# Moving one weight split on ScalarE behind the first half of each unit

## The chip, the cores and the metric

The kernel runs on one core of one Trainium2 chip. Its metric is the device time of one execution in microseconds (us). TensorE does the matrix products, VectorE (DVE in the profile) and ScalarE (ACT) the elementwise work, GpSimd (POOL) a little of it, and SyncE (SP) issues most loads. The engines run side by side and meet only at semaphores.

## The reference

The program computes two transformer blocks on 512 tokens of 1024 features. The change lies in the expert layer of the first block, cut here to what matters:

```
s_top, i_top = top_k(s, 16)                    # per token, head and half: 16 keys
best, pos    = top_k(sums of pairs, 16)        # 16 experts per token and head
g            = softmax(best)
a            = gelu(einsum('thkd,td->thk', expert_u[ib], xb))
w            = g * a
out          = einsum('thk,thkd->td', w, expert_v[ib])
```

There are 16384 experts, 8 heads and 16 experts per head. The kernel does not gather rows of `expert_u`. It multiplies all of `expert_u` with all tokens, builds a dense table of the gate weights (expert by token, zero where an expert was not chosen), multiplies the two, and then multiplies by all of `expert_v`.

## The kernel before

Each product is made three times over. A float32 weight chunk (128 x 2048) is split in a high part `wH`, which ScalarE copies with rounding (`split_hi`, line 296), and a low part `wL = stage - wH`, which VectorE subtracts (`split_lo`, line 301). TensorE then adds three products into one PSUM tile (`three`, lines 331, 334 and 335): high weights by low data, low by high, high by high.

A chunk passes through a pipeline: SyncE loads it into one of two staging buffers (line 285), ScalarE writes `wH` (four slots), VectorE writes `wL`, and TensorE waits for that (`chunk`). The load of chunk k waits until chunk k-2 is split.

The first half of the expert layer walks through 64 units, one chunk of `expert_u` (256 experts) each. A unit has two halves m = 0 and 1: 24 products into one PSUM bank (`tile`), which ScalarE turns to gelu values (`unit_gelu`, line 690). After both halves ScalarE issues the store of the 256 x 512 result (`unit_store`, line 695).

In units 20 to 51, which are 32, the dense gate table is built alongside. This is done in 128 groups of four tokens, four groups per unit, here called a, b, c and d. For each group VectorE makes two one-hot tables and scales one of them (`hits`: lines 1222, 1224, 1226). TensorE multiplies them, four matmuls per group (`spread_four`, line 1708), and ScalarE copies the product from PSUM (`spread_copy`, line 703). Every second unit ScalarE also issues a store of the gathered table (line 708).

The orders are written out by hand and each engine keeps its own:

- TensorE: half 0, groups a and b, half 1, groups c and d.
- VectorE: hits a, hits b, `split_lo` of the chunk two units ahead, hits c, hits d. Hits may run up to four groups ahead of TensorE, since there are four pairs of tables.
- ScalarE: `split_hi` of the chunk two units ahead, gelu of half 0, copies a and b, gelu of half 1, copies c and d, stores.

VectorE's order stands in these lines, which the change leaves as they are:

```
for g in range(4):
    hits(4 * q + g, first=q == 0)
    if g == 1:
        split_lo(dve, C_PEER + W_FIRST + 2 + q)
```

The waits of a group on TensorE are for its hits and for the copy of the group four before:

```
pe.wait_ge(s_w["hits"], g0 + 1 + 16 * i)
if not first:
    pe.wait_ge(s_w["copied"], g0 - 3 + 16 * i)
```

Of the kernel before, what the change touches and what calls it, by code (L numbers as in the profile page):

```python
# [42 lines left out]
CHUNK, STAGES, SLOTS = 2048, 2, 4  # L43
# [3 lines left out]
C_UQ, C_UKV, C_OUT, C_QUERY, C_PEER = 10, 11, 12, 16, 24  # L47
# [26 lines left out]
W_FIRST = 20  # L74
# [19 lines left out]
def build(nc, A, O):  # L94
    out = O.get("out")
    with ExitStack() as ctx:
# [190 lines left out]
        def landed(k, i=0, per=0):  # L287

            return 16 * (k // STAGES + 1) + i * (16 * per // STAGES)

        def split_hi(act, k, n=CHUNK, i=0, per=0):

            act.wait_ge(ld_stage[k % STAGES], landed(k, i, per))
            if k >= SLOTS:
                act.wait_ge(w_begun, k - SLOTS + 2 + i * per)
            act.activation(wH[k % SLOTS][:, 0:n], stage[k % STAGES][:, 0:n], ACT.Copy).then_inc(w_hi, 1)  # L296
# [210 lines left out]
        def _(act):  # L507
# [177 lines left out]
            def unit_gelu(s0, m, i=0):  # L685

                act.wait_ge(s_u["a"], 2 * s0 + m + 1 + 8 * i)
                if m == 0 and s0 >= 2:
                    act.wait_ge(s_u[f"st{s0 % 2}"], 16 * (s0 // 2) + 32 * i)
                act.activation(ga[s0 % 2][:, m, :], ps[:, 2 * (s0 % 2) + m, :], ACT.Gelu).then_inc(s_u["gelu"], 1)  # L690

            def unit_store(s0, i=0):

                act.wait_ge(s_u["gelu"], 2 * s0 + 2 + 8 * i)
                act.dma_start(gd[s0 + 4 * i], ga[s0 % 2][:, :, :]).then_inc(s_u[f"st{s0 % 2}"], 16)

            def spread_copy(g0, i=0):

                par = (g0 // (TB // 4)) % 2
                if g0 % (TB // 4) == 0:  # L700
                    act.wait_ge(s_w[f"st{par}"], 16 * i)
                act.wait_ge(s_w["prod"], g0 + 1 + 16 * i)
                act.activation(wst[par][:, :, 4 * (g0 % (TB // 4)):4 * (g0 % (TB // 4)) + 4],
                               ps[:, 4 + g0 % 4, :].rearrange("p (t i) -> p i t", t=4),
                               ACT.Copy).then_inc(s_w["copied"], 1)
                if g0 % (TB // 4) == TB // 4 - 1:
                    act.wait_ge(s_w["copied"], g0 + 1 + 16 * i)
                    act.dma_start(wd[g0 // (TB // 4) + 2 * i], wst[par][:, :, :]).then_inc(s_w[f"st{par}"], 16)
# [14 lines left out]
                        gate_exp(tt)  # L723
            with act.Fori(0, (W_END - W_FIRST) // 4) as i:
                for q in range(4):
                    split_hi(act, C_PEER + W_FIRST + 2 + q, CHUNK, i, 4)
                    for m in range(2):
                        unit_gelu(W_FIRST + q, m, i)
                        for g in range(2):
                            spread_copy(4 * q + 2 * m + g, i)  # L730
                    unit_store(W_FIRST + q, i)
            with act.Fori(0, (PEER_STEPS - W_END) // 4) as i:
                for q in range(4):
# [1291 lines left out]
```

## Time and profile before

| what | value |
|---|---|
| median of 3 runs | 3494.82 us (3490.74 to 3495.03) |
| profiled execution, its own time | 3490.74 us |
| its span, first to last instruction | 3489.0 us |
| TensorE matmul busy | 3124.5 us, 90% |
| VectorE busy | 2121.8 us, 61% |
| ScalarE busy | 1027.5 us, 29% |
| chain that ended last | PE 84%, DVE 12% |
| mean granted TensorE clock | 0.937 |

The span is what the trace covers; the device time lies 1.74 us above it. Busy shares are means over stages that are limited by different engines, so the stage that the change touches has to be read by itself. The granted clock is given as a share of 2.4 GHz: 1.00 is the upper level and 0.50 the lower (1.2 GHz), and a value between them is a mean over time.

### The profile page before, as it was taken

The numbers are of one execution on the slowest core, as the hardware profiler recorded it, in microseconds if no ns is written. First come the engines' busy times: TensorE is split into PE (matmuls) and PEld (weight loads), VectorE is DVE, ScalarE is ACT, GpSimd is POOL, SyncE is SP. The second block draws the span as 40 slices with busy tenths as digits, with TensorE's granted clock in tenths as the row PEclk, the third lists the DMA queues.
The fourth block names the chain that finished last, engine by engine and source line by source line (L and its number), as shares of the span: only waits on it lengthen the run. The fifth ranks groups of instructions, "written<-read, shape, count | busy, mean of one in ns | idle before, by whom it ended". The sixth has DMA issues, their size and how long they took to land.

```text
span 3489.0 us, 38219 instructions
## 1 busy us (share of the span) xinstructions
PE 3124.5 (90%) x13704; PEld 2431.4 (70%) x13704; DVE 2121.8 (61%) x3298; ACT 1027.5 (29%) x1294; POOL 90.0 (3%) x46
## 2 busy tenths in 40 slices
PE   3987688999999999999999999389997987589997
PEld 2743356888888888788888887268885763368885
DVE  5466848975666662244444443767777567757776
ACT  3200434333333333222222222122223235222222
POOL 0000000000000000000000000310001000110000
PEclk8975899999999999999999999699998998699998
DMA  4233012343444444555555552112231210012231
GB/s 186 86 121 114 28 36 75 122 145 144 176 181 181 179 181 161 193 192 189 190 189 189 190 190 91 54 61 90 97 101 56 84 61 1 24 54 97 90 102 55
DMA packets 130788, 414.77 MB, mean 119 GB/s; under 512 B 7696, under 2 KB 73616, under 8 KB 98448
## 3 DMA queue, kind: packets, MB, share of 16 engines
q1 hardware_dynamic: 118032, 344.45, 28.7%
q10 hardware_dynamic: 12672, 69.21, 5.0%
q8 instruction: 51, 0.84, 0.1%
q14 instruction: 33, 0.27, 0.0%
HBM read 344.42 MB, written 69.21 MB: 119 GB/s over the span
## 4 chain that ended last, share of the span: by engine, by line
PE 84%; DVE 12%; ACT 1%; issue 1%; POOL 1%; DMA 1%; SPq 0%; POOLq 0%; DVEq 0%; ACTq 0%
PE ps L331 24%; PE ps L334 24%; PE ps L335 24%; PE ps L1708 3%; PE ps L1474 2%; PE ps L1577 1%; PE ps L1562 1%; DVE sb_stats L1394 1%; DVE sb_scr L876 1%; PE ps L1870 1%; DVE sb_dv L1405 1%; POOL sb_hL L1442 1%; PE ps L1650 1%; DVE sb_wbuf L365 1%; DVE sb_wL L301 1%
## 5 line engine op out<-in xcount | busy, mean ns | idle before, releaser
L331 PE MATMUL ps<-sb_hL,sb_wH 128*128 128x512 f32 x2256 | 912.0, 404 | 144.2 <-POOL sb_hL L373 40.7
L301 DVE TENSOR_TENSOR sb_wL<-sb_stage,sb_wH 128x2048 fp32r<-128x2048 f32 (+2 forms) x257 | 540.0, 2102 | 753.5 <-ACT sb_wH L296 753.0
L335 PE MATMUL ps<-sb_hH,sb_wH 128*128 128x512 f32 x2256 | 888.0, 394 | 0.0
L334 PE MATMUL ps<-sb_hH,sb_wL 128*128 128x512 f32 x2256 | 886.9, 393 | 0.0
L331 PEld LDWEIGHTS ps<-sb_hL,sb_wH 128*128 128x128 f32 x2256 | 429.0, 190 | 258.2 <-issue 109.8
L296 ACT ACTIVATE sb_wH<-sb_stage 128x2048 fp32r<-128x2048 f32 (+2 forms) x257 | 447.4, 1758 | 396.2 <-PE ps L331 343.4
L334 PEld LDWEIGHTS ps<-sb_hH,sb_wL 128*128 128x128 f32 x2256 | 429.9, 191 | 91.2 <-issue 5.6
L335 PEld LDWEIGHTS ps<-sb_hH,sb_wH 128*128 128x128 f32 x2256 | 428.3, 190 | 93.5
L331 PE MATMUL ps<-sb_waL,sb_wH 128*128 128x512 f32 x1024 | 402.1, 393 | 8.3 <-issue 8.3
L334 PE MATMUL ps<-sb_waH,sb_wL 128*128 128x512 f32 x1024 | 403.9, 394 | 0.0
L335 PE MATMUL ps<-sb_waH,sb_wH 128*128 128x512 f32 x1024 | 397.8, 388 | 0.0
L1299 DVE TENSOR_TENSOR sb_xT<-sb_xT,ps 128x512 f32<-128x512 f32 x352 | 230.9, 685 | 64.3 <-PE ps L335 64.3
L331 PEld LDWEIGHTS ps<-sb_waL,sb_wH 128*128 128x128 f32 x1024 | 192.6, 188 | 53.8 <-issue 8.7
L335 PEld LDWEIGHTS ps<-sb_waH,sb_wH 128*128 128x128 f32 x1024 | 192.5, 188 | 43.1
L334 PEld LDWEIGHTS ps<-sb_waH,sb_wL 128*128 128x128 f32 x1024 | 192.9, 188 | 38.3
L690 ACT ACTIVATE sb_ga<-ps 128x512 f32<-128x512 f32 x128 | 76.8, 600 | 447.2 <-PE ps L335 447.2
L781 ACT ACTIVATE sb_gel<-sb_gcv 128x512 f32<-128x512 f32 x44 | 27.9, 634 | 500.1 <-DVE sb_gcv L1323 500.1
L331 PE MATMUL ps<-sb_faL,sb_wH 128*128 128x512 f32 x352 | 140.5, 399 | 11.8 <-issue 11.8
L335 PE MATMUL ps<-sb_faH,sb_wH 128*128 128x512 f32 x352 | 139.1, 395 | 0.0
L334 PE MATMUL ps<-sb_faH,sb_wL 128*128 128x512 f32 x352 | 138.4, 393 | 0.0
L747 ACT ACTIVATE sb_waH<-sb_scr 128x512 fp32r<-128x512 f32 x128 | 74.3, 627 | 202.5 <-DVE sb_scr L1255 188.3
L1708 PEld LDWEIGHTS ps<-sb_scr 128*128 128x128 f32 x1024 | 124.1, 191 | 4.9
(285 smaller groups left out, 3206.4 us busy)
## 6 DMA issues: line engine op xcount, KB each, us to landing
sb_stage<-u_l SPq DMA_DIRECT2D x64, 1024.0 KB, 5.0
sb_stage<-v_l SPq DMA_DIRECT2D x64, 1024.0 KB, 6.9
sb_stage<-up_l SPq DMA_DIRECT2D x44, 1024.0 KB, 4.8
g_scratch<-sb_ga ACTq DMA_DIRECT2D x64, 512.0 KB, 2.7
w_scratch<-sb_wst ACTq DMA_DIRECT2D x16, 2048.0 KB, 6.3
sb_wg<-w_scratch SPq DMA_DIRECT2D x32, 1024.0 KB, 7.2
sb_scr<-g_scratch SPq DMA_DIRECT2D x64, 512.0 KB, 3.4
sb_stage<-down_l SPq DMA_DIRECT2D x44, 512.0 KB, 3.5
```

The costliest lines, as they stand in the source:

```text
L296: act.activation(wH[k % SLOTS][:, 0:n], stage[k % STAGES][:, 0:n], ACT.Copy).then_inc(w_hi, 1)
L301: dve.tensor_tensor(wL[k % SLOTS][:, 0:n], stage[k % STAGES][:, 0:n], wH[k % SLOTS][:, 0:n], ALU.subtract).then_inc(w_split, 1)
L331: m = pe.matmul(dst, lh, rl, start=first, stop=False)
L334: pe.matmul(dst, ll, rh, start=False, stop=False)
L335: return pe.matmul(dst, lh, rh, start=False, stop=last)
L365: chained(eng.tensor_tensor(buf[r % 2][:, :, e:width - e], a[:, :, e - l:width - e - l], a[:, :, e + rt:width - e + rt], ALU.add))
L690: act.activation(ga[s0 % 2][:, m, :], ps[:, 2 * (s0 % 2) + m, :], ACT.Gelu).then_inc(s_u["gelu"], 1)
L747: act.activation(waH[s0 % 2][m][:, :], wa[m], ACT.Copy).then_inc(s_e["hi"], 1)
L876: dve.reciprocal(scr[:, 4, :], var).then_inc(rec_done, 1)
L1299: dve.tensor_tensor(xT[:, d, :], xT[:, d, :], ps[:, 4 + d % 4, :], ALU.add).then_inc(s["added"], 1)
L1474: pe.matmul(ps[:, norm_bank(name), :], tab[:, ONES, :], scr[:, k % 2, :], start=k == 0, stop=k == nkt - 1).then_inc(s["sum"], 1)
L1708: m = pe.matmul(ps[:, 4 + g0 % 4, q * P:(q + 1) * P], oneJ[g0 % 4][:, q, :], oneI[g0 % 4][:, q, :], start=True, stop=True)
```

## The change

On ScalarE, in the loop over units 20 to 51, `split_hi` of the chunk two units ahead moves from the start of the unit to a place behind the gelu of half 0 and the copies of groups a and b. It is the same instruction on the same data. Nothing else in the program changes. The same edit holds for all 32 units, as the loop runs eight times over four.

```diff
             with act.Fori(0, (W_END - W_FIRST) // 4) as i:
                 for q in range(4):
-                    split_hi(act, C_PEER + W_FIRST + 2 + q, CHUNK, i, 4)
                     for m in range(2):
                         unit_gelu(W_FIRST + q, m, i)
                         for g in range(2):
                             spread_copy(4 * q + 2 * m + g, i)
+                        if m == 0:
+                            split_hi(act, C_PEER + W_FIRST + 2 + q, CHUNK, i, 4)
                     unit_store(W_FIRST + q, i)
```

ScalarE at the start of the loop over units 20 to 51, in the kernel before (`sb_wH` and `sb_stage` are the split, `sb_ga` the gelu, `sb_wst` the copy of a group; REGISTER_ALU rows compute semaphore values, ISA rows wait):

```order
L295 ISA [waits ld_stage0]
L296 ACTIVATE sb_wH<-sb_stage 128x2048 [waits w_begun]
L687 ISA
L689 REGISTER_ALU [waits units_a]
L690 ACTIVATE sb_ga<-ps 128x512 [waits units_st0]
L701 REGISTER_ALU
L702 REGISTER_ALU [waits wbuild_st0]
L703 ACTIVATE sb_wst<-ps 128x128x4 [waits wbuild_prod]
```

The same place in the changed kernel:

```order
L689 ISA [waits units_a]
L690 ACTIVATE sb_ga<-ps 128x512 [waits units_st0]
L701 REGISTER_ALU
L702 REGISTER_ALU [waits wbuild_st0]
L703 ACTIVATE sb_wst<-ps 128x128x4 [waits wbuild_prod]
L702 REGISTER_ALU
L703 ACTIVATE sb_wst<-ps 128x128x4 [waits wbuild_prod]
L293 REGISTER_ALU
L295 ISA [waits ld_stage0]
L296 ACTIVATE sb_wH<-sb_stage 128x2048 [waits w_begun]
```

The split now stands behind one wait for TensorE's half 0 and two waits for its products of groups a and b (`wbuild_prod`).

VectorE in the same loop of the changed kernel, from the last step of hits b to the first of hits c; its order is that of before, and its lines are one higher:

```order
L1227 TENSOR_TENSOR sb_scr<-sb_scr,sb_fromsel 128x512
L300 ISA
L301 TENSOR_TENSOR sb_wL<-sb_stage,sb_wH 128x2048 [waits w_hi]
L1220 REGISTER_ALU
L1223 ISA [waits wbuild_prod]
L1223 TENSOR_TENSOR sb_scr<-sb_tab,sb_fromsel 128x512
```

`w_hi` is what ScalarE's `split_hi` raises. Nothing moved on this engine; hits c and d stand behind the `split_lo` that waits for the moved instruction.

## Rows read from the trace of the kernel before

**Rows 1.** The page's first section: busy us, share of the span, instructions.
```profile
PE 3124.5 (90%) x13704; PEld 2431.4 (70%) x13704; DVE 2121.8 (61%) x3298; ACT 1027.5 (29%) x1294; POOL 90.0 (3%) x46
```
**Rows 2.** Busy time by stretch: us, PE, PEld, DVE, ACT, POOL, clock, DMA share, GB/s.
```profile
860.00:1340.00 480.00, 480.00 (x2630) 415.50 (x2629) 303.90 (x413) 180.73 (x229) 0.00 (x0) 1.00 0.48 180
```
**Rows 3.** Chain that ended last, in time: start us, us, what; units 20 to 51.
```profile
868.02 1.78 PE ps L1708 x16
...
1325.40 1.78 PE ps L1708 x16
```
**Rows 4.** Groups by line, 862 to 1327 us: busy us, mean ns, idle before.
```profile
L1708 PE MATMUL ps<-sb_scr 128*128 128x128 f32 x1024 | 124.5, 275 | 0.0
...
L301 DVE TENSOR_TENSOR sb_wL<-sb_stage,sb_wH 128x2048 fp32r<-128x2048 f32 x32 | 73.4, 2293 | 159.6 <-ACT sb_wH L296 159.6
L296 ACT ACTIVATE sb_wH<-sb_stage 128x2048 fp32r<-128x2048 f32 x32 | 61.4, 1919 | 22.4 <-issue 21.5 <-ACT sb_ga L690 0.6
```
**Rows 5.** Timeline of TensorE's weight loads: start us, us, engine, line, operation.
```profile
1007.47 0.19 PEld L331 LDWEIGHTS ps<-sb_hL,sb_wH 128*128 128x128 f32 x1
...
1012.84 1.98 PEld L1708 LDWEIGHTS ps<-sb_scr 128*128 128x128 f32 x16
...
1020.10 1.98 PEld L1708 LDWEIGHTS ps<-sb_scr 128*128 128x128 f32 x16
...
1021.99 0.19 PEld L331 LDWEIGHTS ps<-sb_hL,sb_wH 128*128 128x128 f32 x1
```
**Rows 6.** Timeline of ScalarE over one unit and the next, columns as in rows 5.
```profile
1009.71 1.92 ACT L296 ACTIVATE sb_wH<-sb_stage 128x2048 fp32r<-128x2048 f32 x1 [1.32 <-issue]
1013.34 0.60 ACT L690 ACTIVATE sb_ga<-ps 128x512 f32<-128x512 f32 x1 [1.71 <-PE ps L335]
1014.15 0.60 ACT L703 ACTIVATE sb_wst<-ps 128x512 f32<-128x512 f32 x1 [0.21 <-PE ps L1708]
1015.04 0.60 ACT L703 ACTIVATE sb_wst<-ps 128x512 f32<-128x512 f32 x1 [0.29 <-PE ps L1708]
...
1022.30 0.60 ACT L703 ACTIVATE sb_wst<-ps 128x512 f32<-128x512 f32 x1 [0.29 <-PE ps L1708]
...
1022.92 1.92 ACT L296 ACTIVATE sb_wH<-sb_stage 128x2048 fp32r<-128x2048 f32 x1
...
1029.56 0.60 ACT L703 ACTIVATE sb_wst<-ps 128x512 f32<-128x512 f32 x1 [0.29 <-PE ps L1708]
```
**Rows 7.** Timeline of VectorE over the same unit, columns as in rows 5.
```profile
1004.67 0.68 DVE L1226 TENSOR_TENSOR sb_scr<-sb_scr,sb_fromsel 128x512 f32<-128x512 f32 x1
1011.66 2.29 DVE L301 TENSOR_TENSOR sb_wL<-sb_stage,sb_wH 128x2048 fp32r<-128x2048 f32 x1 [6.31 <-ACT sb_wH L296]
1013.87 0.69 DVE L1222 TENSOR_TENSOR sb_scr<-sb_tab,sb_fromsel 128x512 f32<-128x512 f32 x1
...
1015.07 0.69 DVE L1226 TENSOR_TENSOR sb_scr<-sb_scr,sb_fromsel 128x512 f32<-128x512 f32 x1
...
1016.88 0.69 DVE L1226 TENSOR_TENSOR sb_scr<-sb_scr,sb_fromsel 128x512 f32<-128x512 f32 x1
...
1020.49 0.69 DVE L1226 TENSOR_TENSOR sb_scr<-sb_scr,sb_fromsel 128x512 f32<-128x512 f32 x1
```
**Rows 8.** Timeline in the second block's attention: TensorE released by VectorE.
```profile
2963.17 0.75 DVE L1388 SCALAR_TENSOR_TENSOR sb_scr<-sb_scr,sb_stats 128x512 f32<-128x512 f32 x1
2963.97 0.71 PEld L1859 LDWEIGHTS ps<-sb_tab,sb_scr 128*128 128x128 f32 x4 [1.35 <-DVE sb_scr L1388]
```
**Rows 9.** The page's DMA issues: count, KB each, us from issue to landing.
```profile
sb_stage<-u_l SPq DMA_DIRECT2D x64, 1024.0 KB, 5.0
```
**Rows 10.** Busy time by stretch in the two attention loops, columns as in rows 2.
```profile
415.00:465.00 50.00, 37.82 (x152) 19.13 (x153) 31.75 (x117) 24.20 (x75) 0.00 (x0) 1.00 0.00 1
2880.00:2960.00 80.00, 60.87 (x208) 25.01 (x208) 64.45 (x183) 47.48 (x114) 0.00 (x0) 0.87 0.00 1
```
**Rows 11.** The page's groups: first products of the expert layer's second half.
```profile
L331 PE MATMUL ps<-sb_waL,sb_wH 128*128 128x512 f32 x1024 | 402.1, 393 | 8.3 <-issue 8.3
```

## The prediction

> **What bounds the kernel now.** I read the page first: TensorE is busy 90% of the span [rows 1]. Then the stage that the change touches, by itself. From 860 to 1340 us TensorE is busy in all 480 us at clock 1.00, VectorE in 304 and ScalarE in 181 [rows 2]. The chain that ended last shows what a unit is made of: a pair of groups (16 matmul records) at 868.02, another at 1325.40, and 62 between them, 64 in all for 32 units. (1325.40 - 868.02) / 63 = 7.26 us per half unit, so 14.52 us per unit [rows 3]. The groups by line say that the gate products never waited (idle 0.0), while VectorE waited 159.6 us for ScalarE's split [rows 4]. So here every wait of TensorE adds to the time, and waits of the other two cost nothing as long as they stay ahead of it. What the reader has to find is how far ahead, and by how much the change uses that up.
>
> **The lead, in one unit.** Times are counted from the unit's first weight load at 1007.47 [rows 5]. TensorE begins groups a and b at 1012.84, which is 5.37, groups c and d at 1020.10, which is 12.63, and the next unit at 14.52 [rows 5]. The two copies of a and b are 0.89 apart (1014.15 and 1015.04 [rows 6]), so d begins 0.89 behind c, at 13.52, and from there to the next unit it is 1.00.
>
> VectorE had hits b done at 1005.35, before this unit began, and then stood until the split's high part came [rows 7]. ScalarE ran that split from 1009.71 to 1011.63 [rows 6], `split_lo` began at 1011.66, hits c at 1013.87, and hits d ended at 1016.88 + 0.69 = 1017.57, which is 10.10 [rows 7]. TensorE wants d at 13.52. The lead is 3.42 us in this unit. In the next one there is no store of the table ahead of the split, it starts at 1022.92, which is 0.93 of its unit instead of 2.24 [rows 6], and the lead is 1.31 larger, 4.73 us.
>
> **The change, step by step.**
>
> *The split, moved.* The copy of group b ends at 1015.04 + 0.60 = 1015.64, which is 8.17; in the next unit at 1029.56 + 0.60 - 1021.99 = 8.17 as well [rows 5, 6]. Between a copy's end and a split behind it the trace shows 0.02 us (1022.90 to 1022.92 [rows 6]). So the split starts at 8.19 in every unit, 5.95 later than before in one and 7.26 in the other, 6.6 in the mean. It ends at 8.19 + 1.92 = 10.11.
>
> *VectorE behind it.* `split_lo` starts 0.03 behind the split (1011.63 to 1011.66 [rows 6, 7]), at 10.14. Hits c start 2.21 behind its start (1011.66 to 1013.87), at 12.35. The last steps of hits c and d start 1.20 and 3.01 behind that (1015.07 and 1016.88 less 1013.87) and take 0.69 [rows 7]: c is done at 14.24, d at 16.05. Both are behind where TensorE wants them.
>
> *TensorE behind it.* From VectorE's end to a weight load that waited for it the trace shows 0.05 us (2963.17 + 0.75 to 2963.97 [rows 8]). Group c then starts at 14.29 instead of 12.63, 1.66 late, and would be through at 15.18. Group d starts at 16.10 instead of 13.52, 2.58 late, of which 1.66 is already spent and 0.92 is a second stop. Only the sum counts. The next unit starts at 16.10 + 1.00 = 17.10.
>
> *Does it grow or shrink from unit to unit?* All clocks of the next unit hang on its own start: the gelu and the copies wait for TensorE, the split for the copies, and hits c and d for the split. Hits a and b of the next unit run right behind hits d and end 1020.49 - 1016.88 = 3.61 behind them, at 19.66 [rows 7]. They are wanted at 17.10 + 5.37 = 22.47, so they keep 2.8 us of lead. It is a steady 2.58 us in each of the 32 units, the first and the last among them.
>
> *What else is queued behind the moved instruction.* On ScalarE it is the gelu of half 1. It waits for half 1, which TensorE leaves at 12.63, and the split ends at 10.11, so there is nothing to pay. ScalarE now gets to its stores and to the next gelu of half 0 sooner, but these waited for TensorE anyway (1.71 us before the gelu [rows 6]). That is worth nothing, since TensorE waited for neither. The load of the chunk two ahead is released by `split_lo` and so issued about 6.6 us later. It is wanted two units on, over 30 us away, and lands in 5.0 us [rows 9]. TensorE wants the split chunk itself at the start of the unit two ahead, some 34 us after the split, with more than 20 us to spare.
>
> *The sum.* 32 units x 2.58 = 82.6 us, all of it on the path, as TensorE had no idle time to take it from. On the profiled execution's own time that is 3490.74 + 82.6 = 3573.3 us. The median of the runs shown is 4.1 us above that execution, which gives 3577.4. I take 3575, between the two, 2.3% slower.
>
> *Bounds of the two costs that the trace of before does not show.* The first is a restart of TensorE in mid stream, two per unit. Below it is nothing, if the 0.05 of [rows 8] is all; above I take another 0.2 us for each of the 64 stops (a full weight load that no matmul covers, 0.19 us [rows 5]), 13 us. I take nothing, as the weight load's own start is what I have counted from, and it was covered before only where I count its lead too. The second is the granted clock under stops of 0.9 and 1.7 us. The nearest rows are the two attention loops, where TensorE's busy share is lower (37.82 of 50 and 60.87 of 80 us): 1.00 in the one and 0.87 in the other [rows 10]. Here it would be busy 14.5 of 17.1 us, 85%, more than in either. I take 1.00, and 0.87 as the other end. A clock above 1.00 does not exist, so there is no gain to bound.
>
> The Trainium skill, TensorE: Matmul & The Clock Gate, section "A second HAM failure mode: psum-queue depth-cycling", speaks against my value: it tells of a kernel whose TensorE idles briefly but often between groups of matmuls, and whose clock went back and forth for that. By that rule the time is that of the clock's rival below, 3612 us, and without it 3575; the trace agrees in the second of the two loops and not in the first.
>
> **The rivals.**
>
> *The clock falls in part.* In a unit of the changed kernel TensorE's own work on the cycle is half 0 and the groups a and b (5.37 + 1.78), and 1.00 from d to the next unit, 8.2 us; half 1 runs while VectorE is late. At the 0.87 of [rows 10], 8.2 us become 9.4, 1.2 more per unit, 39 us over 32. That makes 3612 us. For it: the stops recur every few us, and TensorE's weights are loaded behind the wait. Against it: the loop with stops at 1.00 and the higher busy share here.
>
> *Restarts cost more*, 13 us as bounded above: 3586 to 3590 us.
>
> *Only the first stop counts.* If the hits of d overlapped more than the rows show, say because TensorE's queue took d's work while c ran, the loss per unit would be the 1.66 of c: 53 us, 3546 us. Against it: d's hits are three VectorE steps strictly behind those of c, 1.81 us, and TensorE needs 0.89 for c.
>
> *Not slower: the lead holds.* The place is VectorE's lead in hits c and d. It decides at whether split, `split_lo` and hits c and d fit between the copy's end at 8.17 and the 13.52 where d is wanted, 5.35 us. If they did, the change would cost 0 and the time would be 3491 to 3495 us. For it speaks that VectorE idles 159.6 us in this stage, 5.0 us per unit [rows 4], against a shift of 6.6 in the mean, so that only 1.6 seem to be missing, and that a four-deep set of tables looks like plenty. Against it: the chain adds up to 0.02 + 1.92 + 0.03 + 2.21 + 3.01 + 0.69 + 0.05 = 7.93, and the idle time cannot be used for c and d, as they stand behind the split in VectorE's order. A refund elsewhere could only come from a wait behind the stage. The first products of the second half wait 8.3 us [rows 11], less than a tenth of the loss, and that wait follows TensorE's own end of the first half.
>
> **How the numbers follow.** The forecast has 0.72 (3565 to 3583 for itself: 2.3 to 2.8 us per unit, and the two levels of runs), the clock 0.11, the restarts 0.09, the first stop alone 0.03, the lead that holds 0.04, and other gains 0.01. The range goes from 3560 to 3606 us: it holds the forecast, the restarts and a clock that falls for part of the stage only, about half of that rival. A measurement of this kernel tells about 0.2%, 7 us, from no change. All cases but the last two are slower than that: slower 0.95, same 0.04, faster 0.01.
>
> **What would show it.** In the changed kernel the pairs of groups on TensorE should no longer be evenly spaced, a unit should take 17.1 us, and the way from the first pair to the last about 539 us instead of 457. TensorE should wait twice per unit for VectorE's line 1227, 1.7 and 0.9 us, 83 us in total. The split should start 0.02 us behind the copy of group b, `split_lo` right behind it, and VectorE's wait for the split, now from 19.66 - 17.10 = 2.56 to 10.14 of a unit, should grow from 159.6 to about 32 x 7.58 = 243 us. The granted clock of the stage should read 1.00. Before 868 us and behind the stage nothing should change but the offset. I am wrong if TensorE shows no wait for VectorE there, if the unit is under 16.5 or over 17.7 us, or if the clock of the stage is under 0.97.

## The result, and the profile after

The changed kernel takes 3574.42 us (median of 4 runs, 3572.54 to 3576.78), the kernel before 3493.60 us in the same comparison. The ratio is 1.0231, 95% interval 1.0215 to 1.0247: slower, by 80.8 us. The forecast was 3575.

The page of the changed kernel, its span and first section. Against [rows 1] TensorE's busy time grew by 26.6 us, 14.3 of it in the gate products (138.8 us below against the 124.5 of [rows 4]), and the span by 82.6:

```profile
span 3571.6 us, 38219 instructions
PE 3151.1 (88%) x13704; PEld 2438.0 (68%) x13704; DVE 2122.0 (59%) x3298; ACT 1022.2 (29%) x1294; POOL 90.1 (3%) x46
```

The stage by itself, in the view by stretch (columns as in [rows 2]). The second row is one of the three stretches of 10 us in which the clock is low. TensorE is no longer busy throughout, and the clock of the stage is 0.99:

```profile
870.00:1410.00 540.00, 482.50 (x2545) 403.72 (x2544) 300.94 (x410) 172.28 (x224) 0.00 (x0) 0.99 0.40 151
...
1060.00:1070.00 10.00, 8.20 (x37) 6.75 (x36) 9.22 (x13) 2.54 (x4) 0.00 (x0) 0.84 0.31 105
```

The groups by line, 862 to 1415 us, which answer to [rows 4]. TensorE's gate products had no wait before; now their weight loads stand 79.5 us. For 65.6 of these the trace names the last step of the hits as what ended the wait. Another 11.5 bear "issue" instead: they are seven stops ahead of group c, and each ended 0.12 us behind that same step. VectorE's wait for the split grew from 159.6 to 248.7 us (the 33rd chunk, behind the stage, has 5.2 of it), and ScalarE's split hardly waits:

```profile
L1709 PE MATMUL ps<-sb_scr 128*128 128x128 f32 x1024 | 138.8, 285 | 57.5 <-DVE sb_scr L1227 57.5
L1709 PEld LDWEIGHTS ps<-sb_scr 128*128 128x128 f32 x1024 | 126.2, 194 | 79.5 <-DVE sb_scr L1227 65.6 <-issue 11.5
...
L301 DVE TENSOR_TENSOR sb_wL<-sb_stage,sb_wH 128x2048 fp32r<-128x2048 f32 x33 | 75.6, 2292 | 248.7 <-ACT sb_wH L296 248.7
L296 ACT ACTIVATE sb_wH<-sb_stage 128x2048 fp32r<-128x2048 f32 x33 | 62.9, 1907 | 1.4 <-issue 1.4
```

One unit in full, to be laid beside [rows 5 to 7]. First the timeline of TensorE's weight loads, then ScalarE, then VectorE; the number in brackets is the wait before:

```profile
1000.28 0.19 PEld L331 LDWEIGHTS ps<-sb_hL,sb_wH 128*128 128x128 f32 x1
...
1005.64 1.98 PEld L1709 LDWEIGHTS ps<-sb_scr 128*128 128x128 f32 x16
1014.50 0.97 PEld L1709 LDWEIGHTS ps<-sb_scr 128*128 128x128 f32 x8 [1.64 <-issue]
1016.24 0.97 PEld L1709 LDWEIGHTS ps<-sb_scr 128*128 128x128 f32 x8 [0.77 <-DVE sb_scr L1227]
1017.13 0.19 PEld L331 LDWEIGHTS ps<-sb_hL,sb_wH 128*128 128x128 f32 x1
...
1007.85 0.60 ACT L703 ACTIVATE sb_wst<-ps 128x512 f32<-128x512 f32 x1 [0.29 <-PE ps L1709]
1008.34 1.91 ACT L296 ACTIVATE sb_wH<-sb_stage 128x2048 fp32r<-128x2048 f32 x1
...
1010.28 2.29 DVE L301 TENSOR_TENSOR sb_wL<-sb_stage,sb_wH 128x2048 fp32r<-128x2048 f32 x1 [7.33 <-ACT sb_wH L296]
1012.49 0.68 DVE L1223 TENSOR_TENSOR sb_scr<-sb_tab,sb_fromsel 128x512 f32<-128x512 f32 x1
...
1013.70 0.68 DVE L1227 TENSOR_TENSOR sb_scr<-sb_scr,sb_fromsel 128x512 f32<-128x512 f32 x1
...
1015.50 0.69 DVE L1227 TENSOR_TENSOR sb_scr<-sb_scr,sb_fromsel 128x512 f32<-128x512 f32 x1
```

Where before 16 loads stood in one row for c and d together, there are two rows of 8, each behind a stop. This unit is one of the seven: its stops are 1.64 and 0.77 us, those of the other 25 units are 1.57 and 0.84, 2.41 together in either kind. The unit takes 1017.13 - 1000.28 = 16.85 us instead of 14.52.

The chain of waits in order of time, the first pair of the stage, three pairs around one unit that is longer, and the first pair of unit 51:

```profile
871.26 1.80 PE ps L1709 x16
...
1039.68 1.80 PE ps L1709 x16
1056.53 1.80 PE ps L1709 x16
1066.74 1.99 PE ps L1709 x8
1074.97 1.80 PE ps L1709 x16
...
1398.12 1.80 PE ps L1709 x16
```

These rows give the account of the 82.6 us of span. A common unit is 16.84 us (1039.68 to 1056.53), 2.32 more than before. Three units of the 31 between the rows are 1.6 us longer still (1056.53 to 1074.97 is 18.44), and each of them has a clock of 0.83 or 0.84 in its stretch of 10 us. The first pair stands at 871.26 instead of the 868.02 of [rows 3]. So: 32 x 2.32 = 74.3, three dips 4.8, the later start 3.2, together 82.3.

Some executions of the kernel before and of four variants, but none of the changed kernel, take 10 to 20 us longer, in the two that were profiled by some 14 us in the expert layer's second half, behind the stage; this is why some ranges below are wide, and why the first variant's median lies above that of before.

### The profile page after: what moved, and what is told of

Read it like the earlier page. It is cut to its first block, busy times and chain, and to the rows that moved or that the text cites. A ratio compares the mean times of both kernels' runs of the same rounds, so it can differ in the third digit from the quotient of the medians.

```text
span 3571.6 us, 38219 instructions
## 1 busy us (share of the span) xinstructions
PE 3151.1 (88%) x13704; PEld 2438.0 (68%) x13704; DVE 2122.0 (59%) x3298; ACT 1022.2 (29%) x1294; POOL 90.1 (3%) x46
## 4 chain that ended last, share of the span: by engine, by line
PE 76%; DVE 15%; issue 3%; ACT 3%; POOL 1%; DMA 1%; DVEq 0%; SPq 0%; ACTq 0%; POOLq 0%
PE ps L331 22%; PE ps L335 22%; PE ps L334 22%; PE ps L1709 3%; ACT sb_wH L296 2%; PE ps L1475 2%; DVE sb_scr L1227 1%; DVE sb_scr L1223 1%; PE ps L1578 1%; PE ps L1563 1%; DVE sb_stats L1395 1%; DVE sb_scr L877 1%; PE ps L1871 1%; DVE sb_wL L301 1%; DVE sb_dv L1406 1%
## 5 line engine op out<-in xcount | busy, mean ns | idle before, releaser
L1709 PE MATMUL ps<-sb_scr 128*128 128x128 f32 x1024 | 138.8, 285 | 57.5 <-DVE sb_scr L1227 57.5
L1709 PEld LDWEIGHTS ps<-sb_scr 128*128 128x128 f32 x1024 | 126.2, 194 | 79.5 <-DVE sb_scr L1227 65.6
```

The lines of the kernel that those rows point to most:

```text
L1709: m = pe.matmul(ps[:, 4 + g0 % 4, q * P:(q + 1) * P], oneJ[g0 % 4][:, q, :], oneI[g0 % 4][:, q, :], start=True, stop=True)
```

## The experiments

All kernels that were run are variants of these two. Times are medians beside runs of the kernel before on the same chip (3493.5 to 3494.5 us).

### VectorE's subtraction out of the way

The late split stays on ScalarE, and `split_lo` moves on VectorE from behind hits b to behind hits d (both loops):

```diff
-                        if g == 1:
+                        if g == 3:
                             split_lo(dve, C_PEER + W_FIRST + 2 + q, CHUNK, i, 4)
```

> The changed kernel, with VectorE's split_lo moved from behind hits b to behind hits d; ScalarE keeps the late split. Theory (the cost is that hits c and d stand behind the split on VectorE): hits c and d no longer wait, TensorE shows no wait at the gate products, a unit is 14.52 us again and the time goes back to that of the kernel before, 3494 us (3488 to 3500), although the split, the subtraction and the load behind it are as late as in the change. Rival (the late split itself costs, through the later load, the later chunk or ScalarE's order): it stays at about 3574 us.

Measured: 3499.08 us, ratio to before 1.0005 (0.9986 to 1.0024). This kernel's groups by line, 862 to 1330 us, columns as in [rows 4]:

```profile
L1709 PE MATMUL ps<-sb_scr 128*128 128x128 f32 x1024 | 124.5, 275 | 0.0
...
L301 DVE TENSOR_TENSOR sb_wL<-sb_stage,sb_wH 128x2048 fp32r<-128x2048 f32 x32 | 73.3, 2292 | 163.2 <-ACT sb_wH L296 163.2
```

No wait of TensorE is left, and its first and last pair of the stage stand at 870.50 and 1327.88 us, 457.38 apart, to the hundredth as before ([rows 3]: 1325.40 - 868.02). The clock of the stage is 1.00. The split, the subtraction and the load are all as late as in the change. So a late split costs nothing; what costs is that hits c and d stand behind it.

### Only one group behind it

The same with `g == 2`, so VectorE's order is hits a, b, c, `split_lo`, hits d.

> The changed kernel, with split_lo between hits c and hits d. Theory: only d is late. split_lo starts at 9.99 of the unit, hits d at 12.20, done at 14.09, its weight load at 14.14, the next unit at 15.03: one stop instead of two, 0.51 us per unit, 16 us in all, 3510 us (3503 to 3517). Rival (two stops cost by themselves, or the late split costs): half of the loss or more stays, 3534 us or above.

Measured: 3509.29 us, 1.0047 (1.0029 to 1.0064). Pairs of groups stand 15.02 to 15.06 us apart (868.05, 883.09, 898.12, 913.15), 0.52 per unit above 14.52. The timeline of weight loads shows c on time and one stop, ahead of d:

```profile
1010.23 1.08 PEld L1709 LDWEIGHTS ps<-sb_scr 128*128 128x128 f32 x8
1011.76 0.97 PEld L1709 LDWEIGHTS ps<-sb_scr 128*128 128x128 f32 x8 [0.45 <-DVE sb_scr L1227]
```

So a unit loses 0.52 us for a stop of 0.45: what a stop costs beyond its length is under 0.1 us.

### The split earlier by one copy and by two

On ScalarE, the split ahead of both copies, or between them:

```diff
                     for m in range(2):
                         unit_gelu(W_FIRST + q, m, i)
+                        if m == 0:
+                            split_hi(act, C_PEER + W_FIRST + 2 + q, CHUNK, i, 4)
                         for g in range(2):
                             spread_copy(4 * q + 2 * m + g, i)
-                        if m == 0:
-                            split_hi(act, C_PEER + W_FIRST + 2 + q, CHUNK, i, 4)
```

> The split is placed behind the gelu of half 0 but ahead of the copies of a and b, so it starts 1.7 us earlier in the unit than in the change (6.35 instead of 8.05). Theory (a loss of one for one behind a threshold): 2.32 - 1.70 = 0.62 us per unit, 20 us, 3514 us (3507 to 3522), and the copies of a and b, now 1.9 us late, cost nothing. Rival (the copies of a and b are on the path): slower than that by 1.9 x 32 = 61 us, about 3575 us. Second rival (no threshold, loss in proportion to the shift of 6.6 us): 4.9 of 6.6, about 3553 us.

Measured: 3512.14 us, 1.0046 (1.0031 to 1.0062).

> The split is placed between the copies of a and b, 0.89 us earlier than in the change. Theory: 2.32 - 0.89 = 1.43 us per unit, 46 us, 3540 us (3532 to 3548). Rival (loss in proportion to the shift): 5.7 of 6.6, about 3563 us.

Measured: 3539.37 us, 1.0120 (1.0092 to 1.0148).

The weight loads of groups a to d around one unit, of the first kernel and then of the second:

```profile
1005.44 1.98 PEld L1709 LDWEIGHTS ps<-sb_scr 128*128 128x128 f32 x16
...
1014.24 0.97 PEld L1709 LDWEIGHTS ps<-sb_scr 128*128 128x128 f32 x8 [0.46 <-DVE sb_scr L1227]
1020.49 1.98 PEld L1709 LDWEIGHTS ps<-sb_scr 128*128 128x128 f32 x16
...
1015.14 1.98 PEld L1709 LDWEIGHTS ps<-sb_scr 128*128 128x128 f32 x16
1023.03 0.97 PEld L1709 LDWEIGHTS ps<-sb_scr 128*128 128x128 f32 x8 [0.68 <-DVE sb_scr L1227]
1024.84 0.97 PEld L1709 LDWEIGHTS ps<-sb_scr 128*128 128x128 f32 x8 [0.84 <-DVE sb_scr L1227]
1031.10 1.98 PEld L1709 LDWEIGHTS ps<-sb_scr 128*128 128x128 f32 x16
```

In the first, the weight loads of a and b begin at 1005.44, 1020.49 and 1035.62, units of 15.05 and 15.13 us, in the mean 0.57 above 14.52. In the second they begin at 1015.14 and 1031.10, 15.96 us, 1.44 above. Expected were 0.62 and 1.43. The copies of a and b, which run 1.0 to 1.4 us later in the first, cost nothing. There the split starts at 1006.36, which is 6.28 of its unit, 1.78 earlier than in the change, and the loss is 1.75 smaller: one for one. A loss in proportion to the whole shift would have made 3553 and 3563 us. The clock is 1.00 in the stage of both.

### The split later still

The same with `m == 1`, so that the split follows the gelu of half 1.

> The split is placed behind the gelu of half 1, ahead of the copies of c and d. The gelu of half 1 ran at 13.04 to 13.64 of a unit, so the split starts at 13.5 to 13.7, about 5.5 us later than in the change. Theory (one for one): 2.32 + 5.5 = 7.8 us per unit, 250 us, a unit of 22.3 us, 3744 us (3730 to 3765) if the granted clock stays at 1.00. TensorE's first stop is then about 7 us long. Rival (the clock answers to long stops): clock of the stage about 0.8 or less, and 3800 us or more.

Measured: 3792.25 us, 1.0851 (1.0829 to 1.0872): between the two expectations, and outside the range of the theory as I had put it. The pair a and b of one unit in the chain of waits, the split in ScalarE's timeline, and then the timeline of TensorE behind its stop:

```profile
990.61 1.78 PE ps L1709 x16
998.40 1.90 ACT L296 ACTIVATE sb_wH<-sb_stage 128x2048 fp32r<-128x2048 f32 x1
1004.48 3.88 PE L1709 MATMUL ps<-sb_scr 128*128 128x128 f32 x16 [6.62 <-DVE sb_scr L1227]
1008.02 0.77 PE L331 MATMUL ps<-sb_hL,sb_wH 128*128 128x512 f32 x1
1008.59 0.63 PE L334 MATMUL ps<-sb_hH,sb_wL 128*128 128x512 f32 x1
1009.02 0.63 PE L335 MATMUL ps<-sb_hH,sb_wH 128*128 128x512 f32 x1
1009.44 0.47 PE L331 MATMUL ps<-sb_hL,sb_wH 128*128 128x512 f32 x1
1009.75 0.39 PE L334 MATMUL ps<-sb_hH,sb_wL 128*128 128x512 f32 x1
```

Two microseconds behind the stop and the whole stage in the view by stretch, columns as in [rows 2]:

```profile
1006.00:1008.00 2.00, 2.00 (x11) 1.97 (x11) 2.00 (x5) 0.60 (x1) 0.00 (x0) 0.50 0.49 197
...
870.00:1630.00 760.00, 547.71 (x2549) 469.73 (x2548) 300.91 (x410) 172.15 (x224) 0.00 (x0) 0.86 0.28 107
```

Behind the stop of 6.62 us (7.04 in the row of the weight loads) the granted clock is 0.50, the lower level, 1.2 GHz. The sixteen products of c and d take 3.88 us instead of 1.95, and the first products of the next unit 0.63 instead of 0.39, until 1009.4. The clock of the stage is 0.86. In the chain of waits the products of c and d take 3.80 to 3.89 us in all 32 units. From the pair a and b to the split it is 998.40 - 990.61 = 7.79 us here. In the change, whose chain has the pair of the unit shown at 1006.03, it is 1008.34 - 1006.03 = 2.31. So the split is 5.48 us later, and one for one this makes 2.32 + 5.48 = 7.80 us. The unit is 23.87 us, 9.35 above 14.52. The 1.55 left over is close to what one dip costs in the changed kernel (18.44 - 16.84 = 1.60). So both expectations hold in part: the lead model for the stop, and a dip behind every stop of this length, 32 of them, 50 us.

### Every second unit

```diff
                 for q in range(4):
+                    if q % 2 == 1:
+                        split_hi(act, C_PEER + W_FIRST + 2 + q, CHUNK, i, 4)
                     for m in range(2):
...
-                        if m == 0:
+                        if m == 0 and q % 2 == 0:
                             split_hi(act, C_PEER + W_FIRST + 2 + q, CHUNK, i, 4)
```

> The change in every second unit only (units 20, 22, ...), the others as before. Theory: each late unit pays 2.3 us by itself and the others nothing, 16 x 2.3 = 37 us, 3531 us (3525 to 3540). Rival (a late unit is made good by the lead of the next, or costs only where another follows): clearly less than half of the change's loss, under 3515 us.

Measured: 3539.87 us, 1.0128 (1.0108 to 1.0148). The chain in order of time, five of its pairs:

```profile
902.43 1.80 PE ps L1711 x16
919.28 1.78 PE ps L1711 x16
926.54 1.78 PE ps L1711 x16
933.80 1.80 PE ps L1711 x16
...
1029.50 1.80 PE ps L1711 x16
1039.71 1.61 PE ps L1711 x8
1047.97 1.78 PE ps L1711 x16
```

A late unit and an unchanged one take 933.80 - 902.43 = 31.37 us, 2.33 above 2 x 14.52: only the late one pays, and it pays all. That is 16 x 2.33 = 37 us. The medians differ by 45. The rest is clock dips: six late units are longer, as the one from 1029.50 (18.47 to the next pair instead of 16.85), 6 x 1.6 = 10 us in the profiled execution. I had left these out, and the time came out at the upper end of the range.

### VectorE's lead measured from the other side

In the kernel before, ScalarE untouched, VectorE does the subtraction of the split once or twice more in the 32 units (the same values are written again):

```diff
             dve.wait_ge(w_hi, k + 1 + i * per)
+            for r in range(again):
+                dve.tensor_tensor(wL[k % SLOTS][:, 0:n], stage[k % STAGES][:, 0:n], wH[k % SLOTS][:, 0:n],
+                                  ALU.subtract).then_inc(s_again, 1)
+                dve.wait_ge(s_again, ...)
```

> The kernel before, with VectorE's subtraction of the split done twice in the 32 units (the same values written once more; about 2.35 us of VectorE time between hits b and hits c). Nothing moves on ScalarE. Theory: VectorE's lead was 3.4 us in one unit and 4.7 in the other, so nothing is lost: 3494 us (3488 to 3500). Rival (VectorE's busy time itself is on the path): 32 x 2.35 = 75 us, 3569 us.

Measured: 3493.79 us, 1.0000 (0.9983 to 1.0017). TensorE did not wait at the gate products (idle 0.0), and the stage was 1329.20 - 871.82 = 457.38 us long.

> As the one before, with the subtraction done three times, about 4.7 us more. Theory: 4.7 - 3.5 = 1.2 us are lost in the units that follow a store of the table, and nothing in the others: 16 x 1.2 = 19 us, 3513 us (3503 to 3522), and TensorE waits in every second unit only. Rival (no lead): 150 us, 3644 us.

Measured: 3514.02 us, 1.0057 (1.0037 to 1.0076), 19.6 us more than before. The weight loads of c and d in one unit without a store of the table ahead of its split and the next with one, and VectorE's three subtractions in the latter:

```profile
1012.51 1.98 PEld L1714 LDWEIGHTS ps<-sb_scr 128*128 128x128 f32 x16
...
1027.38 0.97 PEld L1714 LDWEIGHTS ps<-sb_scr 128*128 128x128 f32 x8 [0.39 <-DVE sb_scr L1232]
1029.19 0.97 PEld L1714 LDWEIGHTS ps<-sb_scr 128*128 128x128 f32 x8 [0.84 <-DVE sb_scr L1232]
...
1018.58 4.62 DVE L304 TENSOR_TENSOR sb_wL<-sb_stage,sb_wH 128x2048 fp32r<-128x2048 f32 x2 [1.64 <-ACT sb_wH L296]
1023.23 2.29 DVE L307 TENSOR_TENSOR sb_wL<-sb_stage,sb_wH 128x2048 fp32r<-128x2048 f32 x1
```

75 us of extra VectorE work are free, and of 150 us only about 20 are paid, in every second unit. This gives the lead of [rows 6, 7] without touching ScalarE. The two extra subtractions take 1023.23 - 1018.58 = 4.65 us, and 19.6 / 16 = 1.2 us are lost in each unit of the one kind, so its lead is about 3.4 us; in the other kind it is at least 4.65.

### Both kernels once more

> The changed kernel once more, unaltered. In the first profile a unit took 16.84 us (+2.32), three units took 1.6 us more with the clock down to about 0.83 for a stretch of 10 us, and the first pair of gate products began 3.2 us later than in the profile of the kernel before. Theory (the steady part belongs to the change, the clock dips to its stops, the start to chance): the unit is 16.84 us again, there are between two and five dips, and the first pair begins anywhere from 868 to 872 us. Rival (the dips came from outside): none or ten, and in stretches without stops too.

Measured: 3574.45 us, 1.0233 (1.0204 to 1.0263). Units of 16.84 us (869.10, 885.94, 902.79), four dips, at 1047.69, 1167.12, 1286.56 and 1406.02 us, and a start at 869.10.

> The kernel before once more, unaltered. Theory: no clock dip between 870 and 1330 us, 14.52 us per unit, and a start of the first pair that differs from 868.02 by up to 4 us, as the code ahead of it is the same in all kernels. Rival (the start of the stage belongs to the change): 868.0 again, within 0.5.

Measured: 3493.66 us, 1.0001 (0.9989 to 1.0012). No dip, clock 1.00 from 870 to 1330, first and last pair at 869.60 and 1326.98, again 457.38 apart. Over all twelve profiles the first pair lies between 868.0 and 872.4 us, though the code ahead of it is the same. So the 3.2 us by which the stage began later in the first profile of the changed kernel are within what the same code ahead of the stage shows from one execution to the next.

## Why the prediction was right, point by point

- **What bounds the stage.** Right: all of VectorE's lateness appears as time, and the variants of where the split or the subtraction stands follow from the same account.
- **VectorE's order carries the cost.** Shown by moving the subtraction behind hits d, which gives back all of it, and behind hits c, which leaves 0.52 us per unit against an expected 0.51.
- **The size of the lead.** 3.42 and 4.73 us were read from the trace. The extra subtractions agree: about 3.4 in the one kind of unit, at least 4.65 in the other. In the change the split came 8.06 - 2.24 = 5.82 and 8.06 - 0.93 = 7.13 us later and cost 2.32 in either kind, which gives 3.50 and 4.81.
- **The split's start** was put at 8.19 of the unit and is at 1008.34 - 1000.28 = 8.06. I had the gap of 0.02 us from a place where a DMA issue stands between copy and split [rows 6]. Where the split stands right behind a copy it begins 0.11 us before the copy's end. From there `split_lo` and the hits take what the sum says: d is done at 15.91 instead of 16.05.
- **From d to the next unit** I had 1.00 us, as the rest of a pair whose second group begins 0.89 after the first. It is 0.89 (1016.24 to 1017.13). The two terms together make 2.32 us per unit of the 2.58 that were forecast, 74.3 instead of 82.6 us. Each term was over-sized by a little over a tenth of a microsecond, in the same direction. Where c and d run in one row, d is therefore wanted at 13.63 of the unit and not at the 13.52 of the prediction.
- **The clock at 1.00** missed in part. The profile reads 0.99, with three dips of 1.6 us. The rival (0.87 for the whole stage, 39 us) did not come, but a small piece of it did, 4.8 us. The Trainium skill, TensorE: Matmul & The Clock Gate, section "A second HAM failure mode: psum-queue depth-cycling", has this mechanism: brief, frequent stops between groups of matmuls and a clock that goes back and forth for them. The trace agrees with it in three units of 32 (four in the second profile) and not in the others. The sign that the prediction set itself, a stage clock under 0.97, did not appear.
- **So the total is closer than its parts, and that is luck.** 82.6 us of span were forecast and 82.6 were found, but the second number is 74.3 + 4.8 + 3.2 and a rest of 0.3: an over-sized loss per unit, dips that were put at nothing, and a later start that no edit made. The medians differ by 80.8, of which the stage's own account, 74.3 + 4.8, explains 79.1.
- **The other signs.** TensorE's two waits per unit were put at 1.7 and 0.9 us, 83 in total, and are 1.6 and 0.8, 79.5 in total. VectorE's wait for the split: 248.7 us for 33 chunks, of which 243.5 for the 32 of the stage, forecast 243. That this fits so well is luck too: a common unit has 7.33 instead of 7.58, and the first unit (11.6) and the three dips make up for it. The way from first to last pair of the stage was 457 and should be 539; from the rows it is about 536, the 1398.12 of unit 51's first pair and some 9 us to its second, less 871.26. The unit was to lie between 16.5 and 17.7 us and takes 16.84.
- **The rivals.** Restarts cost under 0.1 us beyond the wait, as the two kernels with one short stop show (0.52 lost for 0.45 waited, and 0.57 for 0.46 to 0.54). The loss of c alone (53 us) and the lead that holds are refuted by the timeline.

That the dips belong to the stops is shown: the clock stayed at 1.00 in the kernel before and in the variant whose late split no work stands behind. What makes a particular stop lower the clock stays open. All 32 units stopped for the same 2.41 us and the clock fell in three or four, 119.4 to 119.5 us apart in both profiles of the changed kernel (1066.74, 1186.20, 1305.67 in the first). With the change in every second unit it fell in six of 16, so fewer such stops did not mean fewer dips. The stops of 0.68 to 0.84 us in the variant between the copies never did it.

No kernel here beats the one before. In this stage its TensorE had no wait to take away.

## What to carry to other kernels

An engine that idles for a third of a stage can still have little lead, when its idle time lies ahead of an instruction that waits and the work that others need stands behind that instruction. Read the lead as a time: when the bound engine wants the result, less when it is done. Then move a producer by up to that much for nothing, and beyond it one for one.

If an instruction has to move behind others, move what waits for it as well: the late split was free once its subtraction stood behind the work that TensorE wanted first.

## What the runs showed of the hardware

- A ScalarE activation that reads SBUF, issued right behind one that reads PSUM, began 0.11 us before the first one's recorded end (1007.85 + 0.60 against 1008.34). Behind a gelu it was 0.10 (1005.86 + 0.60 against 1006.36, in the variant with the split behind the gelu). With a DMA issue between them it began 0.02 us behind it.
- Short stops lowered TensorE's granted clock now and then. With stops of about 1.6 and 0.8 us in every unit of 16.84, it fell in three or four of 32 units, at 1.6 us each, and with the same stops in every second unit in six of 16. With one stop of about 0.5, or two of 0.68 to 0.84 us, it stayed at 1.00. With one of 7.0 us it fell in every unit.
- VectorE's release of a waiting weight load took 0.05 us at group d in every unit of the changed kernel, as in [rows 8]. At group c it took 0.05 us in 25 units (1405.79 + 0.68 to 1406.53 in the last) and 0.12 us in seven, the first of the four units in each pass of the loop but the first pass (1013.70 + 0.68 to 1014.50 in the unit shown). Why stays open.
